# First normalisation of a conformer and gMLP trunk: where the squares of x are made and how TensorE adds them up

**Trace summary.** One profiled execution on the slowest core, in us unless ns is written; L12 is line 12 of the kernel. 1 busy time (PEld: TensorE's weight loads), 2 busy tenths in 40 slices (PEclk: granted clock), 3 DMA queues, 4 the chain that ended last, 5 costly groups with the idle time before them and its releaser, 6 DMA issues.

```text
span 652.1 us, 11644 instructions; the slowest of 8 cores (648.6 to 652.1 us)
## 1 busy us (share of the span) xinstructions
PE 632.3 (97%) x4693; PEld 597.2 (92%) x4693; DVE 392.6 (60%) x780; ACT 311.5 (48%) x535; POOL 110.8 (17%) x122
## 2 busy tenths in 40 slices
PE   3999999999999999999999999899999998999998
PEld 2889999988889999999999999888899998999996
DVE  3687899975774868555555555656134105665664
ACT  4645554326553765554555554676321124444343
POOL 0000000100000437444444422343000010000000
PEclk9999999998999999999999999999999998999999
DMA  8673313203342556555555599535387795999920
GB/s 246 197 241 129 130 65 106 86 1 79 87 161 67 194 194 202 194 187 194 190 170 169 182 293 345 202 130 193 130 262 261 257 309 185 312 328 337 329 69 32
DMA packets 21668, 121.43 MB, mean 186 GB/s; under 512 B 2272, under 2 KB 5600, under 8 KB 8432
## 3 DMA queue, kind: packets, MB, share of 16 engines
q1 hardware_dynamic: 21616, 120.70, 55.9%
HBM read 120.17 MB, written 0.52 MB: 185 GB/s over the span
## 4 chain that ended last, share of the span: by engine, by line
PE 83%; DVE 11%; ACT 3%; DMA 1%; issue 1%; SPq 0%; ACTq 0%; DVEq 0%
PE ps L605 48%; PE ps L634 16%; DVE acc L1479 5%; PE ps L934 5%; PE ps L1064 4%; PE ps L863 3%; PE ps L659 2%; DVE wl L1402 2%; PE ps L841 2%; DMA xnew<-xw 1%; PE ps L1035 1%; ACT rk L1179 1%; DVE kraw L1495 1%; DVE kl L1503 1%; ACT wh L1082 0%
## 5 line engine op out<-in xcount | busy, mean ns | idle before, releaser
L605 PE MATMUL ps<-hx,wh 128*128 128x258 f32 (+1 forms) x704 | 127.3, 282 | 0.0
L1082 ACT ACTIVATE wh<-raw 128x1024 fp32r<-128x1024 f32 x110 | 114.7, 1052 | 25.0 <-PE ps L605 19.7
L1402 DVE TENSOR_TENSOR wl<-raw,wh 128x1024 fp32r<-128x1024 f32 x83 | 105.2, 1274 | 21.5 <-ACT wh L1082 21.5
L605 PEld LDWEIGHTS ps<-hx,wh 128*128 128x128 f32 x704 | 108.7, 189 | 0.1
L605 PE MATMUL ps<-hx,wl 128*128 128x258 f32 (+1 forms) x352 | 99.0, 281 | 0.0
L516 POOL TENSOR_TENSOR wl<-raw,wh 128x1024 fp32r<-128x1024 f32 x27 | 65.1, 2411 | 122.1 <-ACT wh L1082 122.1
L634 PEld LDWEIGHTS ps<-hf,ring 128*128 128x128 f32 x704 | 82.9, 193 | 1.5
L634 PE MATMUL ps<-hf,ring 128*128 128x130 f32 (+1 forms) x704 | 83.4, 277 | 0.0
L605 PEld LDWEIGHTS ps<-hx,wl 128*128 128x128 f32 x352 | 66.7, 189 | 0.0
L1330 ACT ACTIVATE tC<-tG,par 128x256 f32<-128x256 f32 (+1 forms) x44 | 24.1, 547 | 76.0 <-DVE tG L1673 76.0
L605 PE MATMUL ps<-hhB,wh 128*128 128x288 f32 (+2 forms) x128 | 45.0, 352 | 10.6 <-DVE hlB L1419 10.4
(11 more groups left out here) (226 smaller groups left out, 1335.8 us busy)
## 6 DMA issues: line engine op xcount, KB each, us to landing
raw<-wstream SPq DMA_DIRECT2D x70, 1024.0 KB, 5.4
ring<-wstream SPq DMA_DIRECT2D x28, 1024.0 KB, 10.1
bm<-bias SPq DMA_DIRECT2D x16, 320.0 KB, 3.0
ringd<-wstream SPq DMA_DIRECT2D x5, 1024.0 KB, 8.0
xold<-xw SPq DMA_DIRECT2D x2, 896.0 KB, 13.0
xnew<-xw SPq DMA_DIRECT2D x4, 384.0 KB, 8.1
x<-xw SPq DMA_DIRECT2D x8, 129.0 KB, 2.9
raw<-wstream SPq DMA_DIRECT2D x2, 512.0 KB, 8.3
```

What stands on the lines that cost most here:

```text
L605: mm = pe.matmul(out, a_, b_, start=first and i == 0, stop=last and i == 2)
L1082: act.activation(wh[:, t % NW, :], raw[:, t // 2 % ND, t % 2 * 1024:(t % 2 + 1) * 1024], ACT.Copy).then_inc(w_hi, 1)
L1402: dve.tensor_tensor(wl[:, t % NW, :], raw[:, t // 2 % ND, t % 2 * 1024:(t % 2 + 1) * 1024], wh[:, t % NW, :].bitcast(F32), ALU.subtract).t ...
```

**Starting point.**

| | us |
|---|---|
| median of 3 runs | 654.43 |
| lowest and highest of them | 653.59, 684.16 |
| the profiled execution | 653.86 |
| its span, slowest core (6) | 652.1 |
| spans of its 8 cores | 648.6 to 652.1 |

**Task.**

```
h = rms_norm(x, g)            # x * rsqrt(mean(x*x over 1024 features) + 1e-6) * g
z = h @ w_in                  # columns: a_lin, a_gate (512 each), q, k, v (512 each)
a = a_lin * sigmoid(a_gate)   # then a causal depthwise convolution with 31 taps, LayerNorm, swish
o = chunked attention(q, k, v)    # own chunk of 64 and the 8 before, q and k normed per head
x = x + concat(a, o) @ w_out
```

**Modification.**

- The sum of the new squares is made by VectorE: it adds squares 1 to 7 one after another onto square 0 (`new_add`), and TensorE multiplies the total with the ones once (`new_sum`), behind weight tile 3 instead of in tile 0.
- The old squares are added in pairs by VectorE; TensorE has 4 products (`old_pair_sum`) instead of 8, two behind tile 6, one behind tile 7 and one in the middle of the first key tile (`OLD_SUMS` is {6: (0, 2), 7: (2, 3), 8: (3, 4)}).
- ScalarE makes all squares. Its 8 high halves of new x stand in a row, ahead of `split(1)` and of all new squares.
- The high halves of old x move from VectorE to ScalarE, each with its square behind it (`old_half_square`).
- ScalarE's `split` 2 to 7 stand ahead of the root of the new positions; VectorE's `low` 2 to 6 stand ahead of `linear(0)`, and `low(7)` behind `gate(0)`.
- `split` 8 and 9, the first taps and the sigmoids are put at other places among the old blocks; `low(8)` stands behind old block 3 and `low(9)` behind old block 7.

```diff
-SPLIT_OLD = {5: 8, 7: 9}
-OLD_SUMS = {5: (0, 3), 6: (3, 6), 7: (6, 8)}
+OLD_SUMS = {6: (0, 2), 7: (2, 3), 8: (3, 4)}
@@ buffers
-        sqx = at("sqx", r_t, [P, 3, WIN])
+        sqn = at("sqn", r_t, [P, 3, NEW])
+        sqo = at("sqo", r_t + 4 * 3 * NEW, [P, 4, OLD])
@@ TensorE
+            def new_sum():
+                pe.wait_ge(const, 7)
+                pe.wait_ge(n0_sum, KB - 1)
+                pe.matmul(bank(7, 0, NEW), ones[:], sqn[:, 0, :], start=True, stop=True).then_inc(st_sum, 1)
+            def old_pair_sum(j):
+                pe.wait_ge(n0_sum, KB + j)
+                pe.matmul(bank(6, 0, OLD), ones[:], sqo[:, 2 * (j % 2), :], start=j == 0, stop=j == KB // 2 - 1).then_inc(
+                    n0_used if j < KB // 2 - 1 else st_sum, 1)
@@ in the loop over the 8 gated-branch tiles
+                    features(t, bank(glu_bank(m, g), 0, GLU), HB, GLU0 - OLD, NEW,
+                             (lambda k: pe.wait_ge(new_lo, k + 1)) if t == T_GLU else None).then_inc(w_used, 1)
+                    if t == T_GLU + 3:
+                        new_sum()
+                    for j in range(*OLD_SUMS.get(t, (0, 0))):
+                        old_pair_sum(j)
@@ ScalarE
+            def new_square(m):
+                if m >= 3:
+                    act.wait_ge(n0_sum, m - 2)
+                act.activation(sqn[:, m and 1 + (m - 1) % 2, :], xnew[:, m, :], ACT.Square).then_inc(n0_sq, 1)
+            def old_half_square(m):
+                act.wait_ge(xold_in[2 * m // KB], 16)
+                act.activation(hhA[:, m, :], xold[:, m, :], ACT.Copy, scale=col(C_MIXG + m)).then_inc(old_hi, 1)
+                if m >= 4:
+                    act.wait_ge(n0_used, m // 2 - 1)
+                act.activation(sqo[:, m % 4, :], xold[:, m, :], ACT.Square).then_inc(n0_sq, 1)
             for m in range(KB):
                 act.wait_ge(xnew_in[m // 2], 16)
                 act.activation(hhB[:, m, :], xnew[:, m, :], ACT.Copy, scale=col(C_MIXG + m)).then_inc(new_hi, 1)
-                if m % 2 == 0:
-                    first_square(0, m)
             split(1)
+            for m in range(KB):
+                new_square(m)
+                if m in (2, 4):
+                    split(1 + m // 2)
+            for t in range(4, 8):
+                split(t)
             act.wait_ge(st_sum, 1)
             root(rstdB[:, OLD:WIN], bank(7, 0, NEW), 1.0 / D, (st_ln, 1), st_exp)
...
             sigmoid(0)
             for m in range(KB):
+                old_half_square(m)
+                if m == 1:
+                    first_tap(0)
                 if m == 2:
+                    sigmoid(1)
+                if m == 3:
+                    split(8)
                     first_tap(1)
                     sigmoid(2)
+            first_tap(2)
+            split(9)
             sigmoid(3)
             act.preload_act_table_set(ROOTS)
             act.wait_ge(st_sum, 2)
             root(rstdB[:, 0:OLD], bank(6, 0, OLD), 1.0 / D, (st_ln, 2), st_exp)
@@ VectorE
             low(1)
+            def new_add(m):
+                dve.wait_ge(n0_sq, m + 1)
+                if m > 1:
+                    dve.wait_ge(n0_sum, m - 1)
+                dve.tensor_tensor(sqn[:, 0, :], sqn[:, 0, :], sqn[:, 1 + (m - 1) % 2, :], ALU.add).then_inc(n0_sum, 1)
+            for m in range(1, KB):
+                new_add(m)
+                if m in (2, 4):
+                    low(1 + m // 2)
+            low(4)
+            low(5)
+            low(6)
             dve.wait_ge(st_exp, 1)
             linear(0)
             gate(0)
...
+            low(7)
             gated(0)
+            next_branches(1)
+            def old_low(m):
                 dve.wait_ge(old_hi, m + 1)
                 dve.scalar_tensor_tensor(out=hlA[:, m, :], in0=xold[:, m, :], scalar=col(C_MIXG + m), in1=hhA[:, m, :].bitcast(F32),
                                          op0=ALU.mult, op1=ALU.subtract).then_inc(old_lo, 1)
+                if m % 2:
+                    dve.wait_ge(n0_sq, KB + m + 1)
+                    dve.tensor_tensor(sqo[:, m % 4 - 1, :], sqo[:, m % 4 - 1, :], sqo[:, m % 4, :], ALU.add).then_inc(n0_sum, 1)
+            for m in range(KB):
+                old_low(m)
+                if m == 2:
+                    gated(1)
                 if m == 3:
                     next_branches(2)
+                    low(8)
                 if m == 5:
                     gated(2)
+            low(9)
             next_branches(3)
             gated(3)
             low(10)
```

More of the change, by code:

```diff
@@ L305, in program @@
         new_hi, new_lo, old_hi, old_lo = sem("new_hi"), sem("new_lo"), sem("old_hi"), sem("old_lo")
-        n0_sq, n0_sqv, n0_sum = sem("n0_sq"), sem("n0_sqv"), sem("n0_sum")
+        n0_sq, n0_sum, n0_used = sem("n0_sq"), sem("n0_sum"), sem("n0_used")
         st_sum, st_ln, st_exp, st_live = sem("st_sum"), sem("st_ln"), sem("st_exp"), sem("st_live")
@@ L1096, in root @@
                 act.activation(dst, dst, ACT.Exp, scale=-0.5).then_inc(exp, 1)
-            def first_square(old, m):
-                n, xin, c = KB * old + m, (xnew, xold)[old], (slice(OLD, WIN), slice(0, OLD))[old]
+            def new_square(m):
                 if m >= 3:
-                    act.wait_ge(n0_sum, (KB - 1) * old + m - 2)
-                act.activation(sqx[:, m % 3, c], xin[:, m, :], ACT.Square).then_inc(n0_sq, 1)
+                    act.wait_ge(n0_sum, m - 2)
[6 more added lines that the diff above has]
+                act.activation(sqo[:, m % 4, :], xold[:, m, :], ACT.Square).then_inc(n0_sq, 1)
             for m in range(KB):
@@ L1108, in _ @@
                 act.activation(hhB[:, m, :], xnew[:, m, :], ACT.Copy, scale=col(C_MIXG + m)).then_inc(new_hi, 1)
-                if m % 2 == 0:
-                    first_square(0, m)
             split(1)
+            for m in range(KB):
[4 more added lines that the diff above has]
+                split(t)
             act.wait_ge(st_sum, 1)
             root(rstdB[:, OLD:WIN], bank(7, 0, NEW), 1.0 / D, (st_ln, 1), st_exp)
-            for t in range(2, 6):
-                split(t)
             def first_tap(m):
@@ L1128, in _ @@
             sigmoid(0)
[L1129 to L1132, removed]
             for m in range(KB):
-                act.wait_ge(xold_in[2 * m // KB], 16)
-                first_square(1, m)
+                old_half_square(m)
+                if m == 1:
+                    first_tap(0)
                 if m == 2:
+                    sigmoid(1)
+                if m == 3:
+                    split(8)
                     first_tap(1)
-                if m == 5:
                     sigmoid(2)
[L1140 to L1143, removed]
+            first_tap(2)
+            split(9)
             sigmoid(3)
@@ L1420, in _ @@
                                          op0=ALU.mult, op1=ALU.subtract).then_inc(new_lo, 1)
[L1421 to L1425, removed]
             low(1)
-            low(2)
-            low(3)
+            def new_add(m):
[10 more added lines that the diff above has]
+            low(6)
             dve.wait_ge(st_exp, 1)
@@ L1441, in next_branches @@
                 gate(m)
-            low(4)
-            low(5)
+            low(7)
             gated(0)
[L1446 to L1454, removed]
+            next_branches(1)
+            def old_low(m):
                 dve.wait_ge(old_hi, m + 1)
@@ L1457, in _ @@
                                          op0=ALU.mult, op1=ALU.subtract).then_inc(old_lo, 1)
+                if m % 2:
[5 more added lines that the diff above has]
+                    gated(1)
                 if m == 3:
                     next_branches(2)
+                    low(8)
                 if m == 5:
                     gated(2)
-                if m in SPLIT_OLD:
-                    low(SPLIT_OLD[m])
+            low(9)
             next_branches(3)
```

**After the run.** New time over old: 0.9957, so close to no change.

The changed kernel took 651.46 us (median of 5 runs, 650.32 to 652.04), the kernel before 654.54; the ratio is 0.9957, 95% interval 0.9939 to 0.9975. Predicted were 651.1 us. A second series of the same kernel gave 0.9965 (0.9952 to 0.9978). Ratios leave out executions in which one die runs at a visibly lower clock; where a median would mix them in (`new_sum_x8`, `halves_early_gap`, `high_on_vector`, `gap_filled`) I use the ratio or the trace instead.

A forecast was written before the change was run, and what follows sets the result against it. The prediction took VectorE's list from its first key block as the bound: that block 3.0 us earlier plus a 0.29 us wait removed gave 3.3 us, span 648.8, profiled time 650.6, median 651.1 us; range 648.3 to 655.3.

The forecast's parts named there:

- The bound: From 60 to about 140 us VectorE's list sets the end; its first key block moves from 59.81 to 56.8, 3.0 us.
- TensorE's times: Tile 1 starts at 18.1, no stop from 21.5; old sum of squares whole at 48.5, key tile ends at 53.3.
- rival (C): TensorE's stop before tile 1: two tiles at the lower clock, old root at 53.6, time 656.2 us; chance 0.08.
- ScalarE and VectorE: Before the old root: ScalarE's second table ends at 48.2, VectorE's work hardly changes, pair adds come ahead of TensorE.
- (A): ScalarE late: load(4) or old x lands 3 us later, or VectorE's adds run slow; old root 51.5, 654.1 us; chance 0.2.
- The key stage: TensorE's 0.29 us wait at 62.33 for a weight half goes, because TensorE is 3.5 us ahead there.
- Nothing behind 142 us is changed, so the 3.3 stay: After the value stage: the whole 3.3 us gained by 142 us reaches the end of the kernel.
- The total: Whole kernel: 3.3 us gained, span from 652.1 to 648.8, median 651.1 us.

The follow-up runs named there:

- new_sum_x8: Changed kernel with its one product for the new sum of squares made 8 times over; two usable executions, 656.47 and 658.73 us.
- halves_early_gap: Changed kernel with weight halves 10 and 11 ahead of ScalarE's last sigmoid and 4 filler products behind weight tile 0; ratio 0.9911 to the kernel before.
- high_on_vector: Changed kernel with the high halves of old x back on VectorE; ratio 1.000 to the kernel before.
- gap_filled: Changed kernel with 4 products of the ones with themselves behind weight tile 0; ratio 0.9959 to the kernel before, from three executions.
- halves_early: Also (3): changed kernel with weight halves 10 and 11 moved ahead of ScalarE's last sigmoid; 649.35 us, ratio 0.9934 to the kernel before.
- before_halves_early: Also (4): kernel before with weight halves 10 and 11 moved ahead of ScalarE's last sigmoid; ratio 1.0011 to the kernel before.
- old_single: Changed kernel with TensorE summing the 8 old squares one by one and VectorE's 4 pair adds gone; ratio 1.000 to the kernel before.
- (8): Changed kernel with weight halves 10 and 11 early and the 512 KB bsp broadcast issued two weight transfers later; ratio 0.9926 to the kernel before.
- halves_early_warm: Changed kernel with weight halves 10 and 11 early and 22 products of the ones before TensorE's first tile; ratio 0.9930 to the kernel before.
- all_three: Changed kernel with weight halves 10 and 11 early, 4 filler products behind tile 0, bsp broadcast later; 648.5 us, ratio 0.9907 to the kernel before.

**Why the prediction was right, and where not.**

**The bound: right for the changed kernel, not for the one before.** Forecast was that the change is worth what it moves VectorE's first key block, not the 7.5 us that leave TensorE. The block moved from 59.81 to 57.03, TensorE's own end of the key tile by over 6 us. In the changed kernel the train behind the old root has one length on all cores, 8.2 us to the key block; shortening it (3) brought the block forward by 3.3 us. In the kernel before the distance was 8.3 on seven of eight cores, and the same edit (4) brought nothing: there the block waited for TensorE's key tile, by a hair. I had put it down to VectorE's list alone.

**TensorE's times: the sum right by two misses that cancel.** I had tile 1 at 18.1; it began at 16.86, because the second weight tile landed 10.2 us after its issue and not 12.0. But tiles 1 to 3 took 11.35 us and not 9.60, since the first 13 matmuls of tile 1 ran at the lower clock. So tile 3 ended at 28.2 for a forecast of 28.0, and the old root came at 48.85 for 48.5. That this sum came out is luck. I had put the slower clock into rival (C) with a chance of 0.08. It happened on 4 and 5 of the 8 cores of the two profiles of this kernel, the slowest of each among them. What (C) got wrong was the size: it took two tiles at the lower level, 48 matmuls; the slow stretches had 12 to 25, cost 1.3 to 2.8 us on the old root, and the two profiled executions still ended 2.6 and 1.5 us ahead of the kernel before.

**ScalarE and VectorE: right.** ScalarE's table was ready at 48.10 for a forecast of 48.2; the 448-column add took 0.62 us, pace 0.54, as taken. The pair adds were in time for TensorE. The condition of (A) wasn't met: the first transfer of old x took 9.0 and `load(4)` 10.9 us to land, not 11.5 and 13.3.

**The key stage: 0.55 and not 0.3 us.** From the key block to the first softmax's reciprocal it is 79.3 us before (78.9 on one core) and 78.7 after, on all cores. The wait at 62.33 is one part of it. The other is TensorE, which was a hair slower than VectorE's list: with a lead it no longer sets the end of the later key tiles, and where the lead is gone (`halves_early`) the 79.3 are back. I had VectorE full there and TensorE full, and did not ask which of the two was slower.

**"Nothing behind 142 us is changed, so the 3.3 stay": this step failed.** By then the core that ended last was 3.3 us ahead (136.50 against 139.83 for the transposes behind the taps); the span ended 2.6 ahead. The position weights' transfer at 206 us landed after 4.3 to 7.2 us on the cores of the changed kernel and after 3.5 to 4.2 before, and TensorE waited on 7 of 8 cores, mostly 0.2 to 0.7 us; on core 2 it stood for 2.1 us and came back at the lower clock (0.79 granted over 214 to 222 us, and 3.64 us for four records that took 1.98 on core 0). Why the transfer is slower stays open. It isn't the earlier start: `old_single`, as late as the kernel before, had 4.2 to 6.5 us. It isn't the broadcast alone (8), and it varies between kernels that are alike there: `new_sum_x8` had 3.4 to 5.0, `halves_early_warm` 3.4 to 4.7, and `before_halves_early`, the kernel before with its halves moved, 3.3 to 4.8.

**The total: near, and in part by luck.** 3.3 us were forecast; 3.1 came by the medians (654.54 and 651.46), 2.8 by the ratio 0.9957 and 2.3 by the second series' 0.9965. What the two slowest cores of the profiles show, stretch by stretch:

| stretch | before, core 6 | after, core 2 | gained, us |
|---|---|---|---|
| start to old root | 51.49 | 48.85 | 2.6 |
| old root to key block | 8.3 | 8.2 | 0.1 |
| key block to the first softmax's reciprocal | 79.3 | 78.7 | 0.55 |
| to the issue of the position weights | 72.0 | 70.4 | 1.6 |
| to their first product (L906, after L899) | 6.3 | 8.6 | -2.3 |
| to the first product with them in the gMLP block (L1035, after L1028) | 267.6 | 269.2 | -1.6 |
| to the end | 167.1 | 165.5 | 1.6 |

Two gains of 1.6 us lie where nothing was changed, and offset most of the 3.9 us lost at 206 us. Both are dips of the clock that core 6 before had and core 2 after did not. The later one, 535 to 550 us, first row before, second row after:

```profile
535.00:550.00 15.00, 13.17 (x97) 12.54 (x96) 6.29 (x16) 7.14 (x12) 0.00 (x0) 0.89 0.46 174
535.00:550.00 15.00, 13.17 (x104) 12.44 (x104) 7.21 (x16) 7.14 (x12) 0.00 (x0) 1.00 0.46 172
```

It isn't a matter of single cores. Granted 0.89 in this stretch stands on 8 of 8 cores of the kernel before and 7 of 8 of `before_halves_early`, but on 3 and 1 of 8 in the two profiles of the changed kernel. On average over the eight cores the changed kernel is 2.6 us ahead at the softmax's reciprocal in its first profile and 3.0 at the end; in its second 1.2 and 2.7. So the mechanism of the forecast is shown up to 142 us, but in the second profile over half of the gain arose behind it. Whether the change has a part in that or chance alone stays open.

**What to carry to other kernels.**

Work taken off the busiest engine is worth only what the next engine's list can follow: look for the instruction at which that list joins, and count back from there what stands between. The same reordering (weight halves out of a dependent train) was worth 0 before and 0.2% after, so edits are to be tried again when the bound has moved. When an engine with a clock of its own is made to wait in its first tiles, look at the granted clock and the spacing of its instructions right behind the wait, on every core: the slowest of eight pays for it. And a total that fits proves little until each stretch of the span has been laid beside the same stretch before.

**What the runs showed of the hardware that was not expected.**

- In the two profiles of the changed kernel TensorE stood still ahead of tile 1 for 0.3 to 3.4 us, and on 9 of the 16 cores it ran at half clock behind it, on six of them at once and on three after 0.4 to 0.9 us at full clock. Those nine had stops of 1.9 to 3.4 us, the other seven of 0.3 to 2.4; the slow stretch lasted 12 to 25 matmuls. With four filler products it was seen on none of 8 (`gap_filled`) and on one of 8 (`all_three`). The fillers also cut what is left of the stop to 1.8 us at most, and the runs don't tell which of the two helps. The Trainium skill, page "TensorE: Matmul & The Clock Gate", section "HAM oscillation — how this bites in real kernels", tells of kernels whose waits for transfers throttle TensorE again and again; these runs agree that a wait between tiles can cost more than its own length.
- The same dip comes later too, at two places. From the end of the taps to the first feed-forward tile, four cores of the kernel before took 78.7 us and four 80.2, and nothing between; on its core 6 the granted clock in 158 to 162 us was 0.71, on core 0 it was 1.00. Near 540 us TensorE waits 1.83 us for VectorE on core 6 of the kernel before and on core 2 of the changed one, and comes back at half clock on the first and at full clock on the second. One such step, 1.5 to 1.6 us, is half of what this change was worth.
- In the first tile the matmuls' spacing was 0.24 us while the windows' granted clock read 0.99 to 1.00; in tile 1 it read 0.50 for the same spacing. At the start of a trace the spacing is the safer witness.
